# The residual stream of a two-layer decoder kept feature-major, with LayerNorm over partitions

## The diff under test

The float residual x becomes feature-major, 16 chunks of 128 features by all 1070 columns, so that `out` and `fd` also have weights stationary and stream the activations in the same three blocks; their panels are 256 output columns wide. The tail products, the token tiles and all the transposes are gone. In the last product before each LayerNorm the first three panels run over all blocks, the other five block by block. LayerNorm's sums run over partitions: VectorE adds each finished chunk to a running sum and, after ScalarE has squared it, to a running sum of squares. TensorE sums both over partitions with a float matrix of 1/2048 (for blocks 0 and 1 during the next block, for block 2 after the first product of the next stage). VectorE then takes the variance, the reciprocal of ScalarE's root, and centres and scales two chunks at a time; ScalarE applies gain and bias into `xTn`. The alpha-scaled gain and bias that x needs for the next residual addition are folded into VectorE's additions, or for layer 1's reload applied by ScalarE. A sixth weight slot lies over `q`, free in part of each layer. Layer 0's result goes to DRAM after its block 2 is normalised. The output is stored feature-major, by block and chunk pair.

```diff
+def way_steps(last):
+
+    if not last:
+        return tuple((p, cc, bi) for p in range(8) for cc in range(2) for bi in range(3))
+    return (tuple((p, cc, bi) for p in range(WIDE) for cc in range(2) for bi in range(3))
+            + tuple((p, cc, bi) for bi in range(3) for p in range(WIDE, 8) for cc in range(2)))
...
+def slot_choice(key):
+
+    if key[0] in ("out", "fg", "fu", "fd") or (key[0] in ("gate", "br") and key[2] > 0):
+        return range(NSLOT + 1)
+    return range(NSLOT)
...
-        xT0 = view(a, X0, [128, 16, NX0], BF16)
-        xTn = view(a, X0 + 3136, [128, 16, T], BF16)
-        x = view(a, 0, [128, 8, D])
+        xT0 = view(a, XF, [128, 16, 512], BF16)
+        xTn = [view(a, XB[i], [128, 16, n], BF16) for i, n in enumerate((414, 384, 272))]
+        x = view(a, 0, [128, 16, T])
+        xsum = view(a, XB[2], [128, T])
+        xsq = view(a, XB[2] + 4 * T, [128, T])
...
+            def column_sums(l, ln, bi):
+                c0, n = blocks(l)[bi]
+                W.wait_ge(xs_, xs_.at(l, ln, 15, bi))
+                for i, c in enumerate((xsum, xsq)):
+                    b = open_bank("xs", l, ln, bi, i, among=(6 + i,))
+                    pe.matmul(ps[b][:, 0:n], lhsT=mean32[:, :], rhs=c[:, c0:c0 + n], start=True,
+                              stop=True).then_inc(full.sem, full.up("xs", l, ln, bi, i))
...
+                for i, (s, cc, bi) in enumerate(pair_steps(first)):
                     need_panel(kg if s == "g" else kv, l, p)
-                    up_product(Wg if s == "g" else Wv, cc, *at, bi, span, kg if s == "g" else kv, l, 2 * p + cc, bi)
+                    up_product(Wg if s == "g" else Wv, cc, *at, bi, blocks(l, width)[bi], kg if s == "g" else kv, l,
+                               2 * p + cc, bi, among=range(6) if first and i == 0 else None)
+                    if first and i == 0:
+                        column_sums(*at, 2)
...
+            def way(l, ln, kind, K, src, part, last):
+
+                at = (l,) if kind == "out" else (l, part)
+                for i, (p, cc, bi) in enumerate(way_steps(last)):
+                    c0, n = blocks(l)[bi]
+                    need_panel(kind, *at, p)
+                    Wd = panel(K, 256, kind, *at, p)
+                    b = open_bank(kind, *at, 2 * p + cc, bi, among=range(6) if last else None)
                     for k in range(K):
-                        lhs = Wd[2 * k // K][:, k % (K // 2), c * 128:(c + 1) * 128]
-                        if l == 0:
-                            ins = pe.matmul(ps[b][:, c * 60:c * 60 + 60], lhsT=lhs,
-                                            rhs=spread(src[:, k, 0:1], (SMP - 14, 2), (1, 30)), start=k == 0, stop=k == K - 1)
+                        if kind == "out":
+                            W.wait_ge(gx, gx.at("br", l, k // 2, "a", k % 2, bi))
                         else:
-                            ins = pe.matmul(ps[b][:, c * 16:c * 16 + 16], lhsT=lhs, rhs=src[:, k, SMP:T], start=k == 0,
-                                            stop=k == K - 1)
-                ins.then_inc(full.sem, full.up(*key))
-
-            def rows_tile(Wd, K, src, t, *key):
-                b = open_bank(*key)
-                for k in range(K):
-                    ins = pe.matmul(ps[b][:, 0:512], lhsT=src[:, k, HALO + t * 128:HALO + t * 128 + 128],
-                                    rhs=Wd[2 * k // K][:, k % (K // 2), :], start=k == 0, stop=k == K - 1)
-                ins.then_inc(full.sem, full.up(*key))
-
...
+                            W.wait_ge(gx, gx.at("fu", l, FIRST[part] + k, bi))
+                        ins = pe.matmul(ps[b][:, 0:n], lhsT=Wd[:, k, cc * 128:(cc + 1) * 128], rhs=src[:, k, c0:c0 + n],
+                                        start=k == 0, stop=k == K - 1)
+                    ins.then_inc(full.sem, full.up(kind, *at, 2 * p + cc, bi))
+                    if cc == 1 and bi == 2:
+                        slots.give(full, kind, *at, p)
+                    if last and bi and (p, cc) == (WIDE, 1):
+                        column_sums(l, ln, bi - 1)
...
+            def square(l, ln, kind, at, ch, bi):
+                c0, n = blocks(l)[bi]
+                W.wait_ge(xa, xa.at(kind, *at, ch, bi))
+                xs = x[:, ch, c0:c0 + n]
+                if ch == 0:
+                    act.activation(out=xsq[:, c0:c0 + n], in_=xs, func=AF.Square).then_inc(xq.sem, xq.up(l, ln, ch, bi))
+                    return
+                i = 2 + len(squares) % 2
+                if len(squares) >= 2:
+                    W.wait_ge(xs_, xs_.at(*squares[-2]))
+                squares.append((l, ln, ch, bi))
+                act.activation(out=gsig[i][:, 0:n], in_=xs, func=AF.Square).then_inc(xq.sem, xq.up(l, ln, ch, bi))
...
+            def affine(l, ln, bi, g):
+                c0, n = blocks(l)[bi]
+                o = 0 if ln == "ln1" else 16
+                W.wait_ge(nrm, nrm.at(l, ln, bi, g))
+                for k in (2 * g, 2 * g + 1):
+                    xs = x[:, k, c0:c0 + n]
+                    dst = xs if (l, ln) == (DEPTH - 1, "ln2") else xTn[bi][:, k, c0 - (0, 414, 798)[bi]:][:, 0:n]
+                    act.activation(out=dst, in_=xs, func=AF.Identity, scale=PV(l, PV_LNG + o + k),
+                                   bias=PV(l, PV_LNB + o + k)).then_inc(xTa.sem, xTa.up(l, ln, bi, k))
...
+            def way_act(l, ln, kind, at):
+                for p, cc, bi in way_steps(True):
+                    ch = 2 * p + cc
+                    square(l, ln, kind, at, ch, bi)
+                    j = ch - 2 * WIDE
+                    if kind == "out" and l and p < WIDE and bi == 2:
+                        x_affine(l, 8 + ch)
+                    if bi and j == 1:
+                        column_square(l, ln, bi - 1)
+                        column_std(l, ln, bi - 1)
+                    if bi == 1 and j >= 2:
+                        affine(l, ln, 0, j - 2)
+                    if bi == 2 and 2 <= j <= 7:
+                        affine(l, ln, 1, j - 2)
+                affine(l, ln, 1, 6)
+                affine(l, ln, 1, 7)
...
+            def added(l, kind, at, ch, bi):
+                c0, n = blocks(l)[bi]
+                W.wait_ge(full, full.at(kind, *at, ch, bi))
+                xs = x[:, ch, c0:c0 + n]
+                b = ps[banks.of(kind, *at, ch, bi)][:, 0:n]
+                if kind == "out" and l == 0:
+                    W.wait_ge(xld[ch], xld[ch].at(l))
+                    ins = dve.scalar_tensor_tensor(out=xs, in0=xs, scalar=ALPHA, in1=b, op0=ALU.mult, op1=ALU.add)
+                elif kind == "out":
+                    W.wait_ge(xz, xz.at(l, ch))
+                    ins = dve.tensor_tensor(out=xs, in0=xs, in1=b, op=ALU.add)
...
+            def column_var(l, ln, bi):
+                n = blocks(l)[bi][1]
+                sq = ps[banks.of("xs", l, ln, bi, 1)][:, 0:n]
+                va = tmpA[0][:, 0:n]
+                W.wait_ge(full, full.at("xs", l, ln, bi, 1))
+                W.wait_ge(xm, xm.at(l, ln, bi))
+                stepped(dve.scalar_tensor_tensor(out=va, in0=sq, scalar=EPS, in1=va, op0=ALU.add, op1=ALU.subtract))
+                dve.tensor_scalar(out=va, in0=va, scalar1=EPS, scalar2=None, op0=ALU.max).then_inc(xv.sem, xv.up(l, ln, bi))
+
+            def column_rstd(l, ln, bi):
+                n = blocks(l)[bi][1]
+                W.wait_ge(sq_, sq_.at(l, ln, bi))
+                dve.reciprocal(out=ps[banks.of("xs", l, ln, bi, 1)][:, 0:n],
+                               in_=tmpA[1][:, 0:n]).then_inc(rs_.sem, rs_.up(l, ln, bi))
+
+            def centre(l, ln, bi, g):
+                c0, n = blocks(l)[bi]
+                mu = ps[banks.of("xs", l, ln, bi, 0)]
+                xs = x[:, 2 * g:2 * g + 2, c0:c0 + n]
+                dve.tensor_tensor(out=xs, in0=xs, in1=spread(mu[:, 0:1], (0, 2), (1, n)),
+                                  op=ALU.subtract).then_inc(xc.sem, xc.up(l, ln, bi, g))
+
+            def scale(l, ln, bi, g):
+                c0, n = blocks(l)[bi]
+                rs = ps[banks.of("xs", l, ln, bi, 1)]
+                xs = x[:, 2 * g:2 * g + 2, c0:c0 + n]
+                W.wait_ge(rs_, rs_.at(l, ln, bi))
+                W.wait_ge(xc, xc.at(l, ln, bi, g))
+                dve.tensor_tensor(out=xs, in0=xs, in1=spread(rs[:, 0:1], (0, 2), (1, n)),
+                                  op=ALU.mult).then_inc(nrm.sem, nrm.up(l, ln, bi, g))
+                if g == 7:
+                    banks.give(nrm, "xs", l, ln, bi, 0)
+                    banks.give(nrm, "xs", l, ln, bi, 1)
+
+            def sum_add(l, ln, kind, at, ch, bi):
+                if ch == 0:
+                    return
+                c0, n = blocks(l)[bi]
+                W.wait_ge(xa, xa.at(kind, *at, ch, bi))
+                if ch > 1:
+                    W.wait_ge(xs_, xs_.at(l, ln, ch - 1, bi))
+                was = x[:, 0, c0:c0 + n] if ch == 1 else xsum[:, c0:c0 + n]
```

(166 more changed lines are left out.)

546 lines of the change are left out of this document (130 added, 416 removed).

## The program it belongs to

```
for l in range(2):
    h = x @ w_in + b_in                       # 2048 -> 11264
    ... three branches (gated mixing, pooling, convolution), each projected to 2048,
    ... merged by sigmoid gates from h
    mix = merged @ w_out                      # 2048 -> 2048
    x = layer_norm(alpha * x + mix, ln1_g, ln1_b)
    f_gate, f_up = split(x @ w_ffn_up)        # 2048 -> 2 * 5632
    ffn = (silu(f_gate) * f_up) @ w_ffn_down  # 5632 -> 2048
    x = layer_norm(alpha * x + ffn, ln2_g, ln2_b)
```

## The kernel as it stood

| | |
|---|---|
| median of 3 runs | 4102.5 us (4100.63 to 4105.09) |
| span of the profiled execution (core 7) | 4100.5 us; the 8 cores 4079.1 to 4100.5 |
| PE busy | 3938.1 us, 96% |
| DVE busy | 1283.5 us, 31% |
| ACT busy | 650.0 us, 16% |
| POOL busy | 196.5 us, 5% |
| share of the chain that ended last | PE 92%, DMA 4%, DVE 2%, issue 1% |
| a reciprocal of 384 columns on DVE (L1031) | 2553 ns |
| the last addition of a product into x (L1288) | starts at 4079.9 us of the span |
| mean granted TensorE clock | 0.983 on core 7 |

### Profiler output for the unedited kernel

The page is one execution under the profiler, slowest core; times in us unless marked ns, Lnnn a source line. Parts: engine busy times, 40 slices in busy tenths (PEclk is TensorE's granted clock), DMA queues, the critical chain, the costliest instruction groups (busy, mean ns, idle before and its releaser), DMA issues.

```text
span 4100.5 us, 65745 instructions; the slowest of 8 cores (4079.1 to 4100.5 us)
## 1 busy us (share of the span) xinstructions
PE 3938.1 (96%) x27196; PEld 2412.1 (59%) x27196; DVE 1283.5 (31%) x2282; ACT 650.0 (16%) x1064; POOL 196.5 (5%) x313
## 2 busy tenths in 40 slices
PE   6999999999999999999899999999899999999996
PEld 3664666664566466466456656666546655655653
DVE  1455422223441211211433653222364311111126
ACT  0234111110300000000132431111112000000002
POOL 1000000000000000000000000000000000000003
PEclk9999999999999999999999999999999999999998
DMA  9642533344334342342366425443634343433342
GB/s 168 144 96 44 113 78 69 71 115 112 62 73 83 62 83 58 76 83 58 97 158 154 82 46 116 78 78 74 162 99 80 75 83 62 83 70 74 74 94 93
DMA packets 80357, 367.02 MB, mean 90 GB/s; under 512 B 12768, under 2 KB 24416, under 8 KB 49120
## 3 DMA queue, kind: packets, MB, share of 16 engines
q0 software_dynamic: 50496, 279.04, 36.4%
q1 hardware_dynamic: 29568, 83.77, 6.2%
HBM read 619.74 MB, written 27.69 MB: 158 GB/s over the span
## 4 chain that ended last, share of the span: by engine, by line
PE 92%; DMA 4%; DVE 2%; issue 1%; ACT 0%; SPq 0%; POOL 0%; another core or an unknown queue 0%; DVEq 0%; ACTq 0%; POOLq 0%
PE ps L457 57%; PE ps L661 19%; PE ps L636 8%; PE ps L580 3%; DMA a<-gdr 1%; PE ps L478 1%; DMA a<-xp 1%; PE ps L466 1%; PE ps L651 1%; PE ps L654 1%; DMA wsl<-w_full 0%; DMA q<-lnv 0%; DMA wsl<-w_down 0%; PE ps L544 0%; DMA wsl<-w_br 0%
## 5 line engine op out<-in xcount | busy, mean ns | idle before, releaser
L457 PE MATMUL ps<-a,wsl 128*128 128x384 bf16 (+4 forms) x16128 | 2474.7, 313 | 40.1 <-DMA wsl<-w_full 28.1
L457 PEld LDWEIGHTS ps<-a,wsl 128*128 128x128 bf16 x16128 | 1575.7, 98 | 884.2 <-issue 51.9
L661 PE MATMUL ps<-wsl,m 128*128 128x512 bf16 x3840 | 844.1, 382 | 20.8 <-DVE m L1212 14.5
L661 PEld LDWEIGHTS ps<-wsl,m 128*128 128x128 bf16 x3840 | 376.5, 99 | 475.1 <-issue 35.7
L1375 DVE TENSOR_TENSOR m<-ps,gsig 128x384 bf16<-128x384 f32 (+2 forms) x264 | 138.4, 524 | 1009.9 <-PE ps L457 1009.9
L636 PE MATMUL ps<-a,wsl 128*128 128x384 bf16 (+2 forms) x2304 | 393.1, 314 | 11.1 <-DMA wsl<-w_br 10.4
L747 ACT ACTIVATE gsig<-ps 128x384 f32<-128x384 f32 (+2 forms) x264 | 122.6, 464 | 1573.2 <-PE ps L457 1573.1
L749 ACT ACTIVATE gsig<-ps,pv 128x414 f32<-128x414 f32 (+2 forms) x336 | 186.6, 555 | 1059.6 <-PE ps L457 1059.5
L636 PEld LDWEIGHTS ps<-a,wsl 128*128 128x128 bf16 x2304 | 225.5, 98 | 131.7 <-issue 14.8
L1208 DVE TENSOR_TENSOR gsig<-ps,gsig 128x384 f32<-128x384 f32 (+2 forms) x192 | 100.6, 524 | 425.7 <-PE ps L636 422.0
L1444 POOL DMA_DIRECT2D wsl<-w_full x192 | 101.8, 534 | 2148.6 <-PE ps L457 1117.8
(11 more groups left out here) (140 smaller groups left out, 1334.8 us busy)
## 6 DMA issues: line engine op xcount, KB each, us to landing
wsl<-w_full POOLq DMA_DIRECT2D x192, 1024.0 KB, 10.5
wsl<-w_down POOLq DMA_DIRECT2D x32, 896.0 KB, 10.9
wsl<-w_br POOLq DMA_DIRECT2D x48, 512.0 KB, 5.2
wsl<-w_down POOLq DMA_DIRECT2D x16, 1024.0 KB, 10.4
q<-lnv SPq DMA_DIRECT2D x20, 512.0 KB, 8.6
a<-gdr SPq DMA_DIRECT2D x32, 270.5 KB, 5.5
a<-gdr SPq DMA_DIRECT2D x32, 263.0 KB, 5.1
a<-xin SPq DMA_DIRECT2D x8, 1024.0 KB, 15.2
```

The costliest lines, as they stand in the source:

```text
L457: ins = pe.matmul(ps[b][:, 0:n], lhsT=Wv[:, k, cc * 128:(cc + 1) * 128], rhs=src[:, k, c0 + off:c0 + off + n], start=k == 0, stop=k == 15)
L661: ins = pe.matmul(ps[b][:, 0:512], lhsT=src[:, k, HALO + t * 128:HALO + t * 128 + 128], rhs=Wd[2 * k // K][:, k % (K // 2), :], start=k == ...
```

## Expected

TensorE was taken to set the pace (busy 96% of the span). 4102.5 - 55 of work - 50 of waits + 101 given back made 4098, put at 4088 us for hiding by banks and overlapping waits; range 4050 to 4125.

## On the chip

New time over old: 0.996, so close to no change.

The kernel takes 4087.9 us (median of five; 4082.1 to 4091.0 in four of them) against 4102.65 before: ratio 0.996, 95% interval 0.9946 to 0.9975. It is faster by 0.4%, and the prediction was 4088.

The account below looks back on a forecast made before the run.

Parts of the forecast that it names:

- TensorE's work falls by some 55 us: Whole kernel: 958.6 us of row products, tails and transposes go; 896 of new products and about 7 of column sums come.
- Of the 69 us of waits 50 go: TensorE's idle time before removed groups, 69.4 us: transposes' waits, those on the merge's last block and half the panel waits go.
- The half of the panel waits that was kept: Waits for weight panels before the removed products: only half were expected to go, within the 50 of 69 us.
- VectorE gives stalls of 22, 28 and 22 us at the inner LayerNorms and 28 at the last: Blocks 1 and 2 need about 69 us of VectorE, 47 (out) or 41 (down) of TensorE; block 2's sums wait.
- Banks, and overlapping waits, should hide some of it: Against the 101 us given back: some should be hidden, so 4098 was put at 4088.
- the sum of 4098: Forecast if all is exposed: 4102.5 less 55 of work and 50 of waits, plus 101 given back.
- The end costs 29 us more: After the last product: 28 us of lag, then some 22 of sums and passes, against a tail of about 21 before.
- The tail of 21 us: End of the kernel before, counted from VectorE's last addition at 4079.9 to 4100.5.

## Review

### Why the predicted time was right, and which of its terms were not

The main cause of the measured outcome: the change removes 125 us of TensorE's time (55.9 of work, 69.4 of waits in front of the removed products), and 89 us of it is given back because VectorE cannot make LayerNorm's sums and passes as fast as TensorE makes the products of the last two blocks. The number that shows it: with VectorE's two running additions narrowed to one column from the third chunk on, and every wait kept, the waits before the column sums fell from 88.9 to 44.2 us and the kernel from 4087.9 to 4039.0 us. The other half is read from the traces, in which VectorE works without a gap while TensorE stands. Another 18 us were lost behind a queue of stores at the layer boundary.

- "TensorE's work falls by some 55 us": the total right, 55.9, the terms not. The new products were priced at 896 us by the cost per column of products of the same kind in the kernel before (1294.8 us for 7680 of 384 columns, 169 ns each), and group by group they cost that (392.0 / 2328 = 168 ns). But groups of different width overlap at their borders, so all of them together held TensorE for 864.7 us (904.2 by groups), 31 less than forecast. The column sums took 26.2 us, not 7, a figure that no row stood behind: six float products of 384 columns in the kernel before took 4.5 us, by which 24 sums make some 17 (an estimate). The rest is the clock, since sixteen of the sums run straight after a stall (0.57 of full clock from 1083.6 to 1087.0 us, right after 10.3 us of standing still, 1.00 from 1087.0 on). The products that the change does not touch came out some 12 us longer, which was not forecast either (7.2 of it in those that read x, 2474.7 to 2481.9). The three differences cancel by luck.
- "Of the 69 us of waits 50 go": too little; all 69.4 went. The half of the panel waits that was kept stood before products that the change removes, and with five slots instead of six, the rest of the change kept, they did not come back either.
- "VectorE gives stalls of 22, 28 and 22 us at the inner LayerNorms and 28 at the last": the mechanism right, the size 12% too large. Measured 19.8, 24.2, 18.7 and 26.4, together 89 against 100. From its first addition of block 1 to the release of block 2's sums VectorE took 68.9, 68.7, 68.0 and 67.8 us, as worked out (69). TensorE worked 49.2, 44.6, 49.3 and 41.4 us in that time where 47 and 41 were worked out, since the column sums, and at the three inner LayerNorms the first product of the next stage (3.0 us), fall into it. The Trainium skill, "VectorE: DVE Perf Modes", section "The TRN2 errata — SBUF-src ops pay a fixed extra latency per instruction", gives (N+151)/0.96 ns for a float tensor_tensor of N columns, which makes 557, 441 and 957; the trace agrees within 2% (551 to 557 ns for 384 columns, 433 to 440 for 272, 948 for 768).
- The stalls have two halves of different kinds. Before block 1's sums TensorE waits for VectorE's last addition of squares (42.2 us in four). Before block 2's sums it waits 2.9 us longer, for the scaling that frees the two banks that hold block 1's mean and reciprocal. This was not in the prediction. With banks of their own the eight waits were 14.1 us shorter.
- "Banks, and overlapping waits, should hide some of it", by which the sum of 4098 became 4088: 10 us without a working. For the banks this step failed: nothing shows that they hide anything, and holding two of them cost the 2.9 us four times. The stalls did come out 11 us below the 100, 8 of them because TensorE had more work of its own in the stretch, as said, and 3 because VectorE took less. Moving the wait hides nothing: when the block sums were issued two products later, it only changed place (42.2 to 31.3 us before block 1's sums, 46.7 to 59.1 before block 2's, 13.3 new for banks), and the kernel became some 10 us slower, while VectorE's own waits for sums rose from 15.2 to 33.9 us.
- "The end costs 29 us more": wrong, it costs 16.4 (11.5 before block 1's sums, plus 35.7 from the last product to the end, where it had been 30.8). The tail of 21 us was taken from VectorE's last addition, while TensorE had ended 10 us before that: the old kernel ended in a VectorE lag of its own, and the new one was charged with it in full.
- Left out altogether: the layer boundary. The stores of x used to leave tile by tile during the last product (2024.6 to 2080.4 us); now all sixteen, of 535 KB each, wait for block 2 and are issued in 14.5 us just ahead of the convolution's rows. TensorE's wait for these rows at the boundary went from 4.6 to 22.9 us. With the stores issued block by block it was 3.6 us, the one time 4058.7 us and the fastest core 18 us shorter. Over the whole kernel this wait rose by 23.5 us, from 10.8 to 34.3; the 5 us beyond the boundary lie mainly at the start of the kernel and differ from core to core. The Trainium skill, "DMA: Bandwidth & Descriptors", section "Two DMAs through the same engine are not ordered", says that descriptors of one queue on one DMA engine start in order; the rows' 29.5 us behind the stores and 2.3 us without them agree.

So 4088 is near the measured time by luck, as terms cancel. In the profiled execution 1 us of work, 19 of waits, 11 of stalls (the last included) and 13 of what follows the last sums were better than forecast, 23.5 at the convolution's rows and 5 at other waits worse. That makes 16 us less than the sum of 4098, where 10 had been put down for hiding; the median lies 6 us above this execution.

### What to carry to other kernels

When work moves to an engine that is only a third busy, compare the two engines product by product in the stretch where they meet, not over the span: here VectorE took 3.0 to 3.5 us per product where TensorE took 1.7 to 2.6, for most of twenty products, four times. Count a tail from the last instruction of the engine that sets the pace, and look at what leaves through a DMA queue in the same moment as the next stage's first small transfer: with the large store issued in pieces as they were ready, TensorE's wait here fell from 22.9 to 3.6 us. A bank or a buffer that is reused at a synchronisation point can be a wait of its own behind the one that was planned.

### What was not expected of the hardware

- A transfer of 264 KB took 29.5 us from issue to landing behind sixteen stores of 535 KB of the same queue, and even the issuing of single transfers of 8 to 512 KB after them took 2.3 to 8.3 us, where the same ones took 0.33 to 0.45 with the stores issued by block.
- With the stores issued by block that transfer landed in 2.3 us, but the shifted read behind it took 16.6 us instead of 5.0.
- After a stall of 10.3 us TensorE's granted clock was 0.57 for the next 3.4 us, near the lower of its two levels (0.50), and 1.00 after that; the mean clock of the kernel fell from 0.983 to 0.978.
- A scalar_tensor_tensor with a per-partition scalar from SBUF and one operand in PSUM took 615 ns for 384 columns where the plain tensor_tensor with an operand in PSUM took 552.
